# First mixing weights and cosine tables over the fold buffers, position products between query groups, short groups beside first halves

**Trace summary.** The page is one execution under the profiler, slowest core; times in us unless marked ns, Lnnn a source line. Parts: engine busy times, 40 slices in busy tenths (PEclk is TensorE's granted clock), DMA queues, the critical chain, the costliest instruction groups (busy, mean ns, idle before and its releaser), DMA issues.

```text
span 1418.7 us, 28169 instructions; the slowest of 8 cores (1410.3 to 1418.7 us)
## 1 busy us (share of the span) xinstructions
PE 1303.2 (92%) x10768; PEld 647.7 (46%) x10768; DVE 516.2 (36%) x883; ACT 798.7 (56%) x993; POOL 126.4 (9%) x187
## 2 busy tenths in 40 slices
PE   1466999989899999999999998999999999999997
PEld 1454455544344544544444443544444444444443
DVE  1477355554233343332122122772121122124343
ACT  4264888878788999999999951673111111111111
POOL 1000111120011121110000000220000000000000
PEclk9988999999999999999999999999999999999998
DMA  8963232310413133233243368663416412023231
GB/s 206 235 118 60 44 75 43 59 62 7 79 27 53 27 53 64 44 54 53 53 79 57 72 117 196 154 217 90 89 30 119 74 31 44 16 76 118 104 119 60
DMA packets 24181, 116.45 MB, mean 82 GB/s; under 512 B 3569, under 2 KB 3698, under 8 KB 19954
## 3 DMA queue, kind: packets, MB, share of 16 engines
q0 software_dynamic: 9072, 65.54, 26.3%
q1 hardware_dynamic: 14978, 49.11, 10.6%
HBM read 163.40 MB, written 16.78 MB: 127 GB/s over the span
## 4 chain that ended last, share of the span: by engine, by line
PE 80%; DMA 7%; DVE 6%; issue 3%; ACT 3%; POOL 1%; SPq 0%; DVEq 0%; ACTq 0%; POOLq 0%
PE PS L417 45%; PE PS L497 11%; PE PS L753 11%; PE PS L513 10%; DVE SB L910 4%; DMA SB<-w_kv 3%; DMA SB<-w_mix 2%; ACT SB L869 2%; DMA x_scratch<-SB 1%; DMA SB<-x 1%; DVE SB L921 1%; PE PS L511 1%; PE PS L481 0%; ACT SB L771 0%; PE PS L616 0%
## 5 line engine op out<-in xcount | busy, mean ns | idle before, releaser
L417 PE MATMUL PS<-SB 128*128 128x512 bf16 (+1 forms) x3328 | 753.4, 376 | 30.7 <-DMA SB<-w_mix 10.4
L869 ACT ACTIVATE SB<-PS 128x1024 bf16<-128x1024 f32 x576 | 561.6, 1025 | 85.1 <-PE PS L497 79.8
L417 PEld LDWEIGHTS PS<-SB 128*128 128x128 bf16 x3328 | 306.1, 99 | 395.2 <-issue 102.7
L910 DVE TENSOR_TENSOR SB<-PS,SB 128x512 f32<-128x512 f32 (+3 forms) x294 | 194.2, 676 | 397.4 <-PE PS L417 251.8
L497 PE MATMUL PS<-SB 64*128 64x512 bf16 x1152 | 225.0, 390 | 6.3 <-ACT SB L869 4.1
L513 PE MATMUL PS<-SB 128*128 128x65 bf16 x4608 | 188.6, 194 | 0.4 <-ACT SB L869 0.4
L900 ACT ACTIVATE SB<-PS 128x512 f32<-128x512 f32 x88 | 52.4, 597 | 241.2 <-PE PS L417 237.2
L513 PEld LDWEIGHTS PS<-SB 128*128 128x128 bf16 x4608 | 160.5, 97 | 52.4 <-issue 51.6
L910 DVE TENSOR_TENSOR SB<-SB 128x512 bf16<-128x512 f32 (+4 forms) x211 | 145.5, 698 | 53.9 <-POOL SB L1230 24.9
L753 PE MATMUL PS<-SB 128*128 128x512 bf16 x704 | 152.1, 379 | 1.0 <-DVE SB L910 1.0
L918 DVE SCALAR_TENSOR_TENSOR SB<-SB,PS 128x512 f32<-128x512 f32 x64 | 44.0, 688 | 219.3 <-PE PS L417 219.3
(11 more groups left out here) (66 smaller groups left out, 344.0 us busy)
## 6 DMA issues: line engine op xcount, KB each, us to landing
SB<-w_mix POOLq DMA_DIRECT2D x32, 896.0 KB, 8.5
SB<-x SPq DMA_DIRECT2D x32, 512.0 KB, 8.3
SB<-w_ada POOLq DMA_DIRECT2D x12, 1024.0 KB, 10.0
SB<-w_gu POOLq DMA_DIRECT2D x11, 1024.0 KB, 8.3
x_scratch<-SB SPq DMA_DIRECT2D x16, 512.0 KB, 6.2
SB<-x_scratch SPq DMA_DIRECT2D x16, 512.0 KB, 3.3
out<-SB SPq DMA_DIRECT2D x16, 512.0 KB, 2.6
SB<-w_dn POOLq DMA_DIRECT2D x2, 2048.0 KB, 21.0
```

The source lines that it names most:

```text
L417: ins = h.matmul(out, lhsT=lhs(k), rhs=rhs(k), start=k == 0, stop=k == n - 1 and not more)
L869: h.activation(out=PT(n), in_=bank((n % 2) * 2, 2), func=AF.Exp, scale=1.0).then_inc(s["exp"], 1)
L910: return h.tensor_tensor(out=out, in0=a, in1=b, op=op)
```

**Old kernel.**

- time before, median of 3: 1420.67 us (1419.52 to 1442.86)
- profiled execution: its own time: 1420.27 us
- profiled execution: span of the slowest core: 1418.7 us
- PE busy: 1303.2 us (92%)
- ACT busy: 798.7 us (56%)
- DVE busy: 516.2 us (36%)
- issues of mixing weights: 32 of 896 KB, median 8.5 us to landing

**Task.**

```python
def fourier_mix(f):
    # per channel group, Re(DFT2 over (positions, group channels))
    fg = f.reshape(B, L, N_FGROUPS, FGROUP_DIM).astype(jnp.float32)
    y = jnp.real(jnp.fft.fft2(fg, axes=(1, 3), norm='ortho'))
    return y.reshape(B, L, F_W).astype(f.dtype)

def merge_branches(attn, four, gate_logits, b_gate, w_attn_proj, w_fourier_proj, w_o):
    g_attn, g_four = jnp.split(jax.nn.sigmoid(gate_logits + b_gate), N_BRANCH, axis=-1)
    merged = g_attn * (attn @ w_attn_proj) + g_four * (fourier_mix(four) @ w_fourier_proj)
    return merged @ w_o
...
h_x = modulate(rms_norm(x, g_norm_mix[layer]), sh_m, sc_m)
qx, kx, vx, fx, glx = split_in_proj(h_x @ w_in_l)
qx = apply_rope(rms_norm(to_heads(qx, N_HEADS), g_q[layer]), cos, sin)
kx = apply_rope(rms_norm(to_heads(kx, N_KV_HEADS), g_k[layer]), cos, sin)
attn_x = blocked_attention(qx, k_all, v_all)     # softmax over 256 context and 2048 latent keys
mix_x = merge_branches(attn_x, fx, glx, ...)
x = x + gt_m * mix_x
x = x + gt_f * swiglu(modulate(rms_norm(x, g_norm_ffn[layer]), sh_f, sc_f), ...)
return rms_norm(x, g_final)
```

**Change tried.** The diff below is cut to its core.

- The first, fourth and seventh load of mixing weights (L = 0, 3, 6) go to a new, sixth slot at 112 KB, where the second fold buffer lies; the load of L = 0 may start after the fourth fold (`ff` 4). L = 1, 4 take slot 0 and L = 2, 5 slot 1, where before the first seven alternated between these two.
- The cosine tables, which lie over the first fold buffer, are loaded before the sine tables and after `ff` 3; before, after the sine tables and `ff` 4. ScalarE's read-out of the sine products waits for `ff` 4.
- Query groups 14 and 15 stand between the position products, after the second and fourth pair. Before, all of 12 to 15 stood ahead of the first pair.
- A short group goes into a step without a long group or with the first half of a two-step group; elsewhere only if it is overdue or if others are ready too. Before, it went into the first step in which it was ready.

```diff
-RINGS = dict(d_x=10, d_ada=4, d_wq=2, d_tabq=2, d_wm=5, ...)
+RINGS = dict(d_x=10, d_ada=4, d_wq=2, d_tabq=2, d_wm=6, ...)
...
-MIX_PLACE = (0, 1, 0, 1, 0, 1, 0, 2) + ...
+MIX_PLACE = (5, 0, 1, 5, 0, 1, 5, 2) + ...
...
-    longs += [("q", i) for i in range(12, 16)]
+    longs += [("q", 12), ("q", 13)]
+    for i in range(8):
+        longs += [("pq", i), ("pp", i)]
+        if i in (1, 3):
+            longs.append(("q", 14 + i // 2))
     longs = [it + (0,) for it in longs]
-    for fg in range(4):
-        for h in range(2):
-            longs += [("pq", fg * 2 + h, 0), ("pp", fg * 2 + h, 0)]
...
-        if ready:
+        if ready and (cur is None or (left and size[cur[0]] == 2) or ready[0][0] < b or len(ready) > 1):
...
-    mix_slot = [sb(o, BF16, (28, 128)) for o in (191.5, 143.5, 175.5, 127.5, 183.5)]
+    mix_slot = [sb(o, BF16, (28, 128)) for o in (191.5, 143.5, 175.5, 127.5, 183.5, 112)]
...
             elif kind == "pq":
                 w.wait_ge(s["pq"], i + 1)
+                w.wait_ge(s["ff"], 4)
...
+            elif p == 4:
+                w.wait_ge(s["qps"], 32)
             else:
-                w.wait_ge(s["qps"], 32)
+                w.wait_ge(s["ff"], 4)
             load_k(mix_slot[p], wmix_d[L % 8], r["d_wm"][p], 28)
...
-                at = (END["pq", 7], END["pp", 7], END["q", 23], END["m1", 7], END["q", 31])[MIX_PLACE[L]] + 1
+                at = (END["pq", 7], END["pp", 7], END["q", 23], END["m1", 7], END["q", 31], END["f", 15] + 4)[MIX_PLACE[L]] + 1
...
-        for i in (1, 0):
+        for i in (0, 1):
             if i == 1:
                 w.wait_ge(s["fps"], 16)
             else:
-                w.wait_ge(s["ff"], 4)
+                w.wait_ge(s["ff"], 3)
             for j in range(2):
                 h.dma_start(out=dft_tab[i][:, j, :, :], in_=...)
```

More of the change, by code:

```diff
@@ L42 @@
  d_cond d_ident d_badac d_gcols d_gk d_tabk d_gq d_cs d_alt d_altc d_gfin d_brow d_dft d_wkv d_wf d_wo d_wd""".split()
-RINGS = dict(d_x=10, d_ada=4, d_wq=2, d_tabq=2, d_wm=5, d_x1=8, d_out=4, d_wgu=2)
+RINGS = dict(d_x=10, d_ada=4, d_wq=2, d_tabq=2, d_wm=6, d_x1=8, d_out=4, d_wgu=2)
 class Port:
@@ L64 @@
 ADA_LATE = ((3, 0), (3, 1), (4, 0), (4, 1), (2, 0), (2, 1), (5, 0), (5, 1))
-MIX_PLACE = (0, 1, 0, 1, 0, 1, 0, 2) + tuple((0, 2, 3)[i % 3] for i in range(12)) + tuple((4, 0, 2, 3)[i % 4] for i in range(12))
+MIX_PLACE = (5, 0, 1, 5, 0, 1, 5, 2) + tuple((0, 2, 3)[i % 3] for i in range(12)) + tuple((4, 0, 2, 3)[i % 4] for i in range(12))
 MIX_BANKS = (6, 7, 0, 1, 2, 3)
```

**Outcome.** Change in run time: -1.1%.

The kernel after takes 0.9891 of the time before (95% interval 0.9872 to 0.9911): 1420.1 us becomes 1420.1 x 0.9891 = 1404.6 us, 15.5 us less (12.6 to 18.2). The ratio compares executions in which both dies ran undisturbed; the plain median of the six runs of after, 1429.83 us, holds disturbed ones. The profiled execution of after took 1403.9 us, its span is 1402.4 us.

A forecast was written before the change was run, and what follows sets the result against it. TensorE was taken to set the attention stage's pace, so only its idle time could be won: 6.5 + 4 + 1.5 = 12 us, less about 2.5 us of new waits, 1420.7 - 9.5 = 1411 us, range 1404 to 1418 us.

The forecast's parts named there:

- The wait for the first mixing weights: At 358 us TensorE's 5.68 us stop and slow restart should both go with the new slot: 6.5 us won.
- The waits for VectorE's copies of short groups: In the attention stage, 9.1 us in 15 TensorE waits; the new rule should win half, 4 us.
- Moving the two query groups: From 290 to 335 us, TensorE idle 5.9 us at granted clock 0.92; moving two groups back should win 1.5 us.
- No gain from the table order: The changed table loads were counted as winning nothing, as no wait for the tables stood out.
- Waits that come back: New waits on VectorE and ScalarE were expected to take back about 2.5 us of the gain.
- The three gross terms: First mixing weights 6.5 us, short groups 4 us and moved query groups 1.5 us, summing to 12 us.
- The way to a slower kernel: Short groups awaiting query read-outs (about 1 us each), exponentials behind the fold, VectorE crowded: over 6.5 us lost, 1423 us.

**Why the prediction was right, and where a step of it missed.**

The time was forecast at 1411 us, between 1404 and 1418, and within 2%; it came to 1404.6 us, in the range by 0.6 us. The change saved 15.5 us (12.6 to 18.2) where 9.5 were forecast, so the time fell into the range, but the size of the gain was set too low.

The cause of the outcome: the pace of the attention stage is TensorE's (busy 99.4 of 100 us from 500 to 600 us in the kernel before), and the change takes three kinds of waits out of it. The slot for the first mixing weights alone saves 6.3 us of the stage (688.05 to 681.75 us, median core), the rule for short groups alone 3.7 us (to 684.35 us), the two query groups moved between the position products alone 2.65 us (to 685.4 us). Together that is 12.65 us of the 13.5 us that the whole change saves on the median core. By the mean of the eight cores the three give 10.8 of 13.2 us. The difference comes in part from how many cores lose their clock in an execution (two of eight before, four with the slot alone), and in part from the wait for the weights, which grows when only one of the other two parts is in (mean of the cores 5.0 us before, 5.6 us with the rule alone, 5.7 us with the move alone).

**The wait for the first mixing weights (forecast 6.5 us): right.** With only the new slot in, TensorE no longer waits (before, 3.9 to 6.4 us by core, as the weights had not landed), the four matmuls there run in 1.02 instead of 1.86 us, behind 0.5 us of waiting for VectorE's copy of a short group that the weights' wait had covered, and the kernel took 0.9954 of the time, 6.5 us less. On the trace's two speeds the Trainium skill, in "TensorE: Matmul & The Clock Gate", section "Part 1: The HAM clock gate", says that the array runs at either 1.2 or 2.4 GHz and that being idle brings it to the lower; 1.86 us against 1.04 us right after a wait agrees.

**The waits for VectorE's copies of short groups (forecast 4 us): right.** Alone the rule saved 3.7 us, and put last into the rest of the change 3.9 us. The seven waits between 370 and 790 us, 4.7 us together, went completely.

**Moving the two query groups (forecast 1.5 us): mis-sized.** The step took the idle time and the lowered clock from 290 to 335 us for a load on VectorE that the move would only spread. It was one chain: the last fold (2.42 and 1.27 us), the work on two query groups and 0.98 us of waiting for GpSimd kept VectorE from reading a third query group out of its PSUM bank, and TensorE's next transposes, whose input was ready, waited 2.41 us for that bank. And the granted clock of 0.92, which the forecast took as given, belonged to two of the eight cores: behind this wait the clock falls on some cores and not on others, which makes them 2.5 us apart (678.1 and 675.6 us with the other parts in and this move left out). With the move no core's clock falls there. So it is worth 1.0 us on a core that keeps its clock anyway, 2.6 us on the median core and 3.4 us on the slowest.

**No gain from the table order (forecast nothing): right for itself, and incomplete.** With the tables loaded late again the kernel takes 5.15 us more in the stage: the first sine product, now four steps earlier, waits 6.47 us. The order wins nothing and carries the move.

**Waits that come back (forecast 2.5 us): mis-sized.** What the runs show of them is 0.6 us at one overdue transpose among the position products, which the 3.9 us of the rule already hold, and a wait of 1.43 us of a position product for the read-out of a query group behind the fold, which the 2.6 us of the move already hold. The three gross terms measured 6.3 + 3.7 + 2.6 = 12.6 us where the forecast had 12, so on the median core the 2.5 us set off against them are most of what was missed. ScalarE's new wait for the fourth fold cost nothing that shows.

**What no term held: the cores.** The time is the slowest core's. Before, the stage ended up to 3.7 us apart, from unequal waits for the first weights and from the clock; after, 0.6 us apart. That gives 14.7 us on the slowest core where the median core gained 13.5. The terms were read on the slowest core, which covers some of it. The last 0.8 us up to 15.5 lie within the interval, and no run traces them further.

The way to a slower kernel (query read-outs holding short groups up by 1 us each, the fold holding ScalarE) did not come: no such wait stands in the attention stage after. One stood in the kernel before: the 2.41 us above are a short group beside a first half that waits for the read-out of a query group just ended. The rule for short groups alone leaves it as it is (2.41 us again); moving the query groups removes it.

**What to carry to other kernels.**

Where one engine sets the pace of a long stage, time its steps by an operation that every step has: two lines of such starts show within a microsecond where a change won and where it gave back. A short piece that borrows a double-buffered bank belongs behind the first half of a two-step group, so that its read-out has a step's time, as long as what held the bank before it is read out by then; pieces of one step have no such place and need another rule. Look at all cores before sizing a gain: a load that lands unequally, or a wait in which the clock falls on some cores only, costs the kernel its worst case, and alone a fix ahead of such a wait looks smaller than it is (moving the query groups took 1.3 us off the slowest core's stage alone, and 3.4 us once the wait for the weights was gone). And compare cores of one kind: against a core that had lost its clock the same move showed 4.9 us, against the median core 2.6 us.

**What the runs showed of the hardware.**

- In one execution of one program the same wait of 2.41 us was followed by half clock on one core and by full clock on another, and the eight cores split four to four in granted clock between 290 and 335 us (0.92 and 1.00); four matmuls took 1.89 or 1.04 us, and the stage came out 2.4 us apart. The Trainium skill says in "TensorE: Matmul & The Clock Gate", "Part 1: The HAM clock gate", that the monitor's window is free-running and that one kernel therefore varies from run to run. The two kinds of cores agree with that; that this is their cause was not tried.
- The load of the first mixing weights, issued at the same place of the program, held the eight cores up for 3.9 to 4.1 us on four of them and 5.7 to 6.4 us on the others; with other work ahead of it, for 4.2 to 7.7 us. In each of the three kernels that have this wait, one core of each pair of neighbours (0 and 1, 2 and 3, 4 and 5, 6 and 7) waited 3.9 to 4.8 us and the other 5.7 to 7.7 us. What gives one of the two the lead stays open.
- With all eight cores in dense matmuls, the granted clock in the profiled execution of the kernel after was 0.98 to 0.99 over the span, and 1.00 in every stretch of the kernel after from 200 to 790 us that was looked at, on all eight cores.
